# Selected attention of the prompt: TensorE's products of constants ahead of each head's transposes are taken out

**Profiler page.** One profiled execution on the slowest core, in us unless ns is written; L12 is line 12 of the kernel. 1 busy time (PEld: TensorE's weight loads), 2 busy tenths in 40 slices (PEclk: granted clock), 3 DMA queues, 4 the chain that ended last, 5 costly groups with the idle time before them and its releaser, 6 DMA issues. The chain is left out here.

```text
span 6376.7 us, 63400 instructions
## 1 busy us (share of the span) xinstructions
PE 5263.4 (83%) x23188; PEld 3414.3 (54%) x23266; DVE 3229.2 (51%) x7070; ACT 1456.5 (23%) x2850; POOL 495.8 (8%) x522
## 2 busy tenths in 40 slices
PE   6999685475789889999989996845748888999997
PEld 4444453254667468874444444533545664788643
DVE  3367464377644267760043765644775442677401
ACT  3410132156243100000033002321553431000000
POOL 3400231000000000000043002400000000000000
PEclk9999566575788999999989995665657899999998
DMA  5231432200000231122132324421000003311222
GB/s 162 96 117 65 116 114 62 70 28 15 12 21 5 114 115 61 61 91 64 49 129 93 118 68 116 121 64 48 28 15 13 19 8 120 112 61 61 89 75 94
DMA packets 309340, 460.79 MB, mean 72 GB/s; under 512 B 72178, under 2 KB 212404, under 8 KB 308564
## 3 DMA queue, kind: packets, MB, share of 16 engines
q1 hardware_dynamic: 276260, 356.03, 16.8%
q0 software_dynamic: 32768, 100.70, 5.2%
HBM read 346.53 MB, written 120.25 MB: 73 GB/s over the span
## 5 line engine op out<-in xcount | busy, mean ns | idle before, releaser
L405 PE MATMUL pp<-w_in,nT 128*128 128x512 f32 x1792 | 815.9, 601 | 0.0
L405 PEld LDWEIGHTS pp<-w_in,nT 128*128 128x128 f32 x1792 | 327.5, 191 | 389.5 <-issue 389.2
L3319 PE MATMUL x<-nT,wgu 128*128 128x272 f32 x2112 | 508.6, 394 | 14.8 <-DMA wgu<-in_w_gate 14.8
L3496 PE MATMUL pm<-w_down,hT 128*128 128x512 f32 x1024 | 448.5, 596 | 27.8 <-DMA hT<-scratch_hT 27.8
L3319 PEld LDWEIGHTS x<-nT,wgu 128*128 128x128 f32 x2112 | 403.0, 191 | 98.7 <-DMA wgu<-in_w_gate 15.3
L3319 PE MATMUL x<-n_sum,w_sum 128*128 128x272 f32 x1408 | 341.0, 396 | 14.7 <-DVE n_sum L3378 14.7
L3496 PEld LDWEIGHTS pm<-w_down,hT 128*128 128x128 f32 x1024 | 195.8, 191 | 274.8 <-issue 274.8
L2517 POOL DMA_INDIRECT kv_sel<-in_cache_kv,kv_idx x256 | 247.3, 966 | 1155.9 <-DVE kv_idx L2660 973.2
L3524 DVE TENSOR_TENSOR x_tile<-pm,x_tile 128x512 f32<-128x512 f32 x32 | 22.1, 692 | 610.5 <-PE pm L3496 610.5
L3402 DVE RECIPROCAL exp_neg<-one_more 128x544 f32<-128x544 f32 x88 | 312.7, 3553 | 3.0
L3319 PEld LDWEIGHTS x<-n_sum,w_sum 128*128 128x128 f32 x1408 | 269.9, 192 | 71.7 <-issue 15.5
(11 more groups left out here) (704 smaller groups left out, 9248.4 us busy)
## 6 DMA issues: line engine op xcount, KB each, us to landing
w_in<-in_w_in SPq DMA_DIRECT2D x14, 2048.0 KB, 9.3
scratch_hT<-hT SPq DMA_DIRECT2D x44, 544.0 KB, 2.9
wgu<-in_w_gate SPq DMA_DIRECT2D x22, 1024.0 KB, 5.4
wgu<-in_w_up SPq DMA_DIRECT2D x22, 1024.0 KB
hT<-scratch_hT SPq DMA_DIRECT2D x16, 1408.0 KB, 7.3
w_down<-in_w_down SPq DMA_DIRECT2D x16, 1024.0 KB
x_all<-scratch_x SPq DMA_DIRECT2D x27, 512.0 KB, 13.1
a_tile<-scratch_pa SPq DMA_DIRECT2D x18, 516.0 KB, 4.6
```

The lines of the kernel that those rows point to most:

```text
L405: ins = pe.matmul(pp[u % 2][:, 0:cw], nT[:, k, t * P:(t + 1) * P], w[:, k, 0:cw], start=(k == 0), stop=(k == KT - 1))
L3319: ins = pe.matmul(out[:, j, :], left[:, k, :], right[:, k, j * QN:(j + 1) * QN], start=(k == 0), stop=(k == HK - 1))
L3496: ins = pe.matmul(pm[b][n][:, :], h[b][:, k, :], weights(k, slice(n * 512, (n + 1) * 512)), start=(k == 0), stop=(k == FT - 1))
```

**Old kernel.**

- Median of 3 runs: 6374.23 us (6372.19 to 6379.14)
- The profiled execution: its own time: 6378.56 us
- Its span in the trace: 6376.7 us
- TensorE busy: 5263.4 us, 83% of the span
- Mean granted TensorE clock: 0.838
- Products taken out: 136 in each layer, 272 in all
- The head part of the stage, layer 1 and layer 2: 1677 to 2097 us and 4842 to 5253 us

**Computes.**

```python
sc = index_scores(iqb, iwb, ik, key_pos[None, :] <= qpos[:, None])
vals, idx = lax.top_k(sc, n_sel)                 # 256 keys of each query
...
s = jnp.where(valid[:, :, None, None, :], s, -jnp.inf)
pr = jax.nn.softmax(s, axis=-1).astype(v_sel.dtype)
o = jnp.einsum('bthgk,btkhd->bthgd', pr, v_sel)
```

**Patch.** The products ahead of the transposes are taken out, with their constants. Nothing else is altered; the line numbers behind them go down by 5 (L2136 is L2131, L2124 is L2121, L2145 is L2140).

```diff
-    WAKE, AWAKE = 10, 2
-    keep_awake = ident[:, 0:P // 2].bitcast(BF16)
-    awake_row = masks[:, CAUSAL_ST:CAUSAL_ST + 2, :].rearrange("p a n -> p (a n)").bitcast(BF16)
...
             if n:
                 pe.wait_ge(pt_r, n)
             if m == 0:
-                for k in range(WAKE if H == 0 else AWAKE):
-                    pe.matmul(pt[:, :], keep_awake, awake_row, start=True, stop=True)
                 pe.wait_ge(p_r, H + 1)
```

**Forecast.** TensorE and its clock were taken to bound the head parts. -46 us given back, +37 at the start of the heads and +30 at tile starts make +21 us on a 6374 us median, rounded to 6396; range 6345 to 6445.

**Outcome.** Run time stayed within half a per cent, up by 0.33%.

The changed kernel takes 6396.45 us (median of 16 runs, 6379.66 to 6416.38); the kernel before, on the same chip, 6375.88 us (16 runs, 6357.15 to 6388.32). The ratio is 1.0033, 95% interval 1.0024 to 1.0042: 21 us slower, where 6396 us was forecast, 21 us over a median of then 6374.23 (the first three runs).

What follows compares the result with a forecast made beforehand.

Steps and rivals of the forecast that it cites:

- Time given back: Head parts: removed products on TensorE's path give back 23 us per layer, -46 us for both, if the clock stays.
- The start: First head to first level of the inverse: both early clock rises are lost, +37 us for both layers.
- The tile starts: Starts of the three further RWKV tiles per layer: one clock rise missed in each layer, +30 us.
- rival C: Chunk part of a tile: clock also falls earlier, as removing hidden pairs thins the work; 6425 to 6440 us, chance 0.20.
- The reading of busy time: Head parts: the clock rule read as occupied time, so a busy TensorE is all that counts; 6336 us, chance 0.07.
- rival A: Tile starts all caught, start of heads regains 2.4 GHz as forecast or earlier; 6365 or 6336 us, chance 0.27.
- The first rival's second number: Start of heads: early rise comes too, only 4 us a layer lost; -38 us, 6336 us, chance 0.07.
- Rival A's other number: Tile starts all caught, start of heads costs its 37 us; -46 + 37 = -9 us, 6365 us.
- Rival D: Head parts: products not on the path, VectorE's chain behind each, clock indifferent; no change, 6374 us, chance 0.10.

Runs made afterwards that it cites:

- the kernel with products at its start alone: Kernel before, with the products kept at heads 0 to 12 and left out at the other 51; 6394.07 us, ratio 1.0022.
- The thin products: Kernel before, all products kept but on 32 rows and 32 columns of the array instead of 128 and 128; 6447.99 us, ratio 1.0095.
- the kernel with all but the start's products: Kernel before, with the products left out at heads 0 to 12 alone; 6393.44 us, ratio 1.0027.
- the kernel with the ten products alone: Kernel before, with the first head's ten products kept and the pairs of all other heads left out; 6410.0 us, ratio 1.0041.
- products in the tile starts, at the second measurement: Kernel before plus eight and five products in TensorE's wait at each RWKV tile's start, all pairs kept, measured again; 6351.19 us, ratio 0.9950.

**Why the prediction was right, and where it was not.**

**Time given back: right, as far as it was measured.** The forecast was 46 us. Tile 1 of the kernel with products at its start alone measures 14 of the pairs at equal clock, 4.5 against 4.7 us forecast. The first head's 3.4 us are in the profile. Tile 3 at nearly the same clock (layer 2 before, layer 1 after) went from 115.7 to 111.9 us with its 13 pairs. Tile 4 gave nothing back: 86.5 us before, 86.7 and 87.0 after. The thin products put the whole between 24 and 56 us.

**The start: right in place, too dear.** The clock stays at 0.50 from the first head to the first level, 46.8 us in layer 1 (forecast: about 45) and, but for 3.4 us, to 4877.7 in layer 2. What it costs: tile 1 is 4.8 us longer in the changed kernel (107.2 in the mean) than with the start's products kept (102.4), although it has given back 3.4 us and 11 pairs on the path, 5.1 us at the forecast's prices; together 13.3 us a layer, 27 in all where I had 37. The other way round, from the kernel with all but the start's products, it is 5.4 + 8.5 = 13.9. The size was off because I let the clock come back only after the level's last products; in the profile it came in the middle of the level, at 1727.2, and 29 us more at half the clock hold 14.5 us of work and no more.

**The tile starts: the right count, half the price, and a loss beside them.** "I take one missed in each layer", 30 us. Of the six rises two were missed, both in layer 2 (4959.6 and 5079.1); the other four came 8 to 9 us after the tile's start. What a missed one costs: tile 2 is 10.3 us longer in layer 2 than in layer 1 of the same profile, with a dip of 7 us in it, and tile 3 is 6.5 us longer (118.4 against 111.9). The kernel with the start's products alone has the same 6.5 us between its two tiles 3, of which one missed the rise. So it is 17 us for both and not 30. The price was too high because the forecast let a missed rise come back only at the first level, since it took the part before for work on 64 rows. In the profile the clock came back about 26 us after the tile's start, ahead of the level, among transposes and values, which use 128 rows.

In tile 2 the rises do hang on the pairs: all six passes with pairs had it by 11 us, four of the six without had it at 25 or later. In tile 3 they do not visibly: in the same six profiles the rise is late in three passes of six with pairs and in four of six without.

The other loss is rival C's mechanism, to which I had given 0.20. With the rise kept, tile 2 of layer 1 still takes 107.1 us in place of 102.0, although about 3 us of pairs were given back in it (7 of its 15 were on the path): some 8 us, and as much in layer 2, where the fall came as far ahead of the tile's end. The clock fell at 1863.7 and 5021.0, in the chunk part, with 0.98 us of waiting in the place of a pair at the first of them. It stands in the profile of each kernel that has no pairs there: the kernel with the ten products alone fell at 1862.6 and 5043.9, that with the start's at 1864.4 and 5032.0. With pairs it came that early once in six passes (without the ten products of the first head, layer 1, 112.5 us); with products in the tile starts, at the second measurement, tile 2 took 100.7 and 115.0 us. So pairs are no guarantee. What I had against it, that the part was held to its end before, was held because of the pairs. I had used a hidden pair's removal as costing nothing in time, and it can cost the clock. Whether it is the hidden pairs of tile 2 or its other ones that hold the clock, no run tells apart.

The tiles add up: +0.4 us in tile 1, +20.5 in tile 2, -7.8 in tile 3 and +0.7 in tile 4 are the 13.6 of the profile, but for rounding. In the forecast's terms, with what was read for each: some -39 given back (26 in tile 1, 5 in tile 2, 8 in tile 3), +27 for the start, +17 for the missed rises, +16 for the earlier falls, and -7 because tile 3 of layer 1 had a long fall of its own before (at 1982.3, now at 2000.2), which is chance. The 16 runs say 21. The terms are each known to some 5 us, and their sum is no better than that. Direction and size were forecast for the right reasons in the main; that the time came out to the microsecond is luck, since the start and the missed rises were priced 23 us too high and the falls in the chunk part were left out of the sum.

**The reading of busy time: rival A falls.** The first rival's second number rests on a busy TensorE holding the clock. The thin products, 473.92 us busy of 497.71 at 0.72, show the contrary. The rule of the Trainium skill ("TensorE: Matmul & The Clock Gate", Part 1), that activity releases the throttle, agrees with this trace if activity is what the array does, and not if it is how long the engine is occupied. Rival A's other number, 6365 us with all tile starts caught, falls with the two missed rises of layer 2 and with the ratio. Rival D, no change, falls with the ratio. That transposes count less (Part 4 there) no run here tested.

**What to carry to other kernels.**

Where a program's clock is near falling, an instruction that writes nothing useful can be worth its time, and an idle engine's wait is the place to try it first: 13 full-array products in each tile's wait won 0.5 to 0.7%. Price such work twice, by its time where it is on the path and by the length of the stretch that would run at half the clock without it; here 46 us stood against about 60. Look at thin parts as well as at long pauses: tile 2, where 8 of 15 pairs in a layer stood ahead of a wait and so gave back nothing, lost the most by their removal, 20.5 us net over both layers.

**What was not expected of the hardware.**

- A product on 32 rows and 32 columns takes 0.226 us to the next one like it and 0.305 us to the full-array transposes behind it, where a full one takes 0.216 us to either, at 2.4 GHz with 512 bf16 elements (medians of 75 and 50 pairs). So most of the extra stands at the change from thin to full. Why is open.
- One program takes different clocks from pass to pass. In one execution of the kernel without the ten products the first tile took 120.9 us in layer 1 and 103.6 in layer 2, with 59 and 22 us at 1.2 GHz, from the same instructions. So one profile of such a kernel proves little, and even 16 runs of each kernel spread over 31 and 37 us.
- In the kernel before, the clock fell with TensorE busy 15.30 of the 17.10 us ahead of it; in the one with thin products it stayed down through 65.89 us busy of 66.19.
